# Attention blocks written out without a loop; the fifth chunk's turning and the inverse rows move to the pair's logit banks, and the scores two halves on stand behind the turning

**Profile.** How to read it: one execution, slowest core, us unless ns; L and a number is a source line. 1 busy time by engine, 2 the same in 40 slices (tenths; PEclk the granted TensorE clock), 3 DMA queues, 4 the chain that set the end, 5 groups by cost and what they waited for, 6 DMA issues and landing times. The chain is left out here.

```text
span 3918.0 us, 52920 instructions
## 1 busy us (share of the span) xinstructions
PE 3080.9 (79%) x18254; PEld 1614.2 (41%) x18255; DVE 1239.9 (32%) x2223; ACT 679.0 (17%) x1518; POOL 365.5 (9%) x387
## 2 busy tenths in 40 slices
PE   3999998688875955999998648757778939969892
PEld 1454454688761432333333123335554523323330
DVE  3313322566655342111110161125553341101114
ACT  2211211111111110000000031126663100000002
POOL 0000000222211000000000211111110000000002
PEclk8999999788987977999999769879999969989996
DMA  5411100322226335788978440031110069987884
GB/s 194 135 34 54 41 24 28 112 66 78 77 84 247 124 150 191 313 314 352 404 295 338 164 163 26 28 118 40 39 39 29 34 247 384 386 345 283 342 332 155
DMA packets 152808, 667.36 MB, mean 170 GB/s; under 512 B 26128, under 2 KB 62128, under 8 KB 121936
## 3 DMA queue, kind: packets, MB, share of 16 engines
q1 hardware_dynamic: 123568, 540.05, 35.9%
q0 software_dynamic: 19504, 72.03, 4.8%
q10 hardware_dynamic: 9584, 53.19, 3.3%
HBM read 595.84 MB, written 69.39 MB: 170 GB/s over the span
## 5 line engine op out<-in xcount | busy, mean ns | idle before, releaser
L1671 PE MATMUL bank<-w,xT 128*64 (+1 forms) x3392 | 754.2, 602 | 60.2 <-DMA w<-in_moe_w 43.4
L490 PE MATMUL bank<-aT,w 128*128 128x512 f32 (+1 forms) x1344 | 499.2, 534 | 8.0 <-DVE short L658 5.9
L1671 PEld LDWEIGHTS bank<-w,xT 128*64 128x64 f32 x3392 | 248.3, 139 | 526.7 <-issue 517.8
L1691 PE MATMUL bank<-w,hT 128*64 (+1 forms) x1696 | 383.0, 605 | 41.5 <-issue 41.3
L490 PEld LDWEIGHTS bank<-aT,w 128*128 128x128 f32 x1344 | 265.4, 198 | 237.9 <-issue 222.1
L1763 DVE TENSOR_TENSOR h<-h,bank 128x512 f32<-128x512 f32 x53 | 36.4, 687 | 792.9 <-PE bank L1671 792.9
L1691 PEld LDWEIGHTS bank<-w,hT 128*64 128x64 f32 x1696 | 122.7, 139 | 300.3 <-issue 300.3
L1973 PE MATMUL bank<-at_w_in,aT 128*128 128x512 f32 x416 | 192.3, 625 | 3.0 <-PEq L116 3.0
L2162 PE MATMUL bank<-eye,probs 128*128 128x128 f32 x640 | 102.0, 291 | 43.4 <-ACT probsT L2225 43.3
L1647 PE MATMUL bank<-eye,x 128*128 128x128 f32 x440 | 65.6, 295 | 82.0 <-DMA x<-moe_x,idx_block 58.2
L1973 PEld LDWEIGHTS bank<-at_w_in,aT 128*128 128x128 f32 x416 | 83.6, 203 | 106.2 <-issue 106.2
(11 more groups left out here) (332 smaller groups left out, 4068.5 us busy)
## 6 DMA issues: line engine op xcount, KB each, us to landing
w<-in_moe_w SPq DMA_DIRECT2D x180, 2048.0 KB, 14.3
ada_w<-in_ada_w SPq DMA_DIRECT2D x48, 1024.0 KB, 8.9
moe_y<-y ACTq DMA_DIRECT2D x53, 512.0 KB, 11.4
w<-in_moe_w ACTq DMA_DIRECT2D x12, 2048.0 KB, 23.5
w<-in_ab_w_in SPq DMA_DIRECT2D x28, 512.0 KB, 3.9
moe_y<-zero POOLq DMA_DIRECT2D x1, 8192.0 KB, 26.7
moe_x<-a SPq DMA_DIRECT2D x13, 512.0 KB, 2.6
at_w_in<-in_at_w_in SPq DMA_DIRECT2D x3, 2048.0 KB, 17.0
```

Of the source, the lines that this page charges most:

```text
L490: mm = pe.matmul(k.bank[3 * s + n][:, 0:width], w[j][:, c, :], aT[:, c, at:at + width], start=(c == 0), stop=(c == KC - 1))
L1671: mm = pe.matmul(k.bank[UP[half]][u * UNIT:(u + 1) * UNIT, :], xT[:, c, u * UNIT:(u + 1) * UNIT], w13[:, r if u else ds(buf[0], 1), half, ...
L1691: mm = pe.matmul(k.bank[Y[half]][u * UNIT:(u + 1) * UNIT, :], hT[:, c, u * UNIT:(u + 1) * UNIT], w2[:, r if u else ds(buf[0], 1), at:at + ...
```

**Starting point.**

| | before |
|---|---|
| median of the times | 3917.81 us |
| the profiled execution's own time | 3919.7 us |
| its span | 3918.0 us |
| mean granted clock of TensorE over the span | 0.894 |
| TensorE / VectorE / ScalarE busy, share of the span | 79% / 32% / 17% |
| attention: first score, end of the last store | 2616.4 us, 2977.0 us |
| in 2790 to 2977 us: TensorE busy, granted clock | 147.60 of 187 us, 0.96 |
| ... VectorE, ScalarE busy | 107.97, 116.81 us |
| TensorE's waits for ScalarE's copies of turned probabilities (L2162) | 43.3 us in 61 waits, longest 1.4 |
| TensorE's first wait for the band mask's load | 18.2 us |
| eight turnings in a row, then the two of the fifth chunk | 1.09 us, 0.44 us |
| VectorE's copy of the fifth chunk (L2291), mean | 424 ns |

**Computes.**

```python
def mixer_c(a_lat, a_ctx, rows, cols, w_in, sink, w_out, ctx_out):
    ...
    def block(start):
        qb = lax.dynamic_slice_in_dim(q, start, Q_BLOCK, axis=1)
        kb = lax.dynamic_slice_in_dim(kp, start, span, axis=1)
        vb = lax.dynamic_slice_in_dim(vp, start, span, axis=1)
        ...
        valid = ((jnp.abs(qpos[:, None] - kpos[None, :]) <= WINDOW)
                 & (kpos[None, :] >= 0) & (kpos[None, :] < L))
        return sink_attend(qb, (kb, kc), (vb, vc), (valid, None), sink_g)

    o = lax.map(block, jnp.arange(L // Q_BLOCK) * Q_BLOCK)

def sink_attend(q, k_parts, v_parts, masks, sink_g):
    ...
    p = jax.nn.softmax(jnp.concatenate(logits + [sink_col], axis=-1), axis=-1)
    ...
        term = jnp.einsum('bkgqs,bskd->bqkgd', p[..., off:off + n].astype(vp.dtype), vp)
```

**Modification.** The loop over passes is written out, so that the two halves at the head of each pass are no longer apart from the halves before them. The fifth chunk's turning goes to the first logit bank of its half, and the inverse rows to the second logit bank of the pair's second half; banks 6 and 7 take five fills a pair where they took eight. The scores of half `m + 2` are issued behind the turning of half `m` (and, in the second half, behind the inverse rows), and wait in addition for VectorE's copy of the fifth chunk and ScalarE's copy of the rows. VectorE copies the fifth chunk ahead of the maxima. The loads at the entry are reordered, and the context values have a semaphore of their own. GpSimd's part keeps its work and loses its loop.

```diff
...
     def fill(m, r):
-        return 8 * (m // 2) + 3 * (m % 2) + r
-
-    def wait_fill(pe, n, f):
-
-        g, x = (f - 2) // 8, (f - 2) % 8
+        return 5 * (m // 2) + (2 * (m % 2) + r if r < 2 else 4)
+
+    def turned_bank(m, r):
+
+        return k.bank[6 + fill(m, r) % 2]
+
+    def late_bank(m):
+        return logit_banks(m)[0]
+
+    def rows_bank(m):
+        return logit_banks(m)[1]
+
+    def wait_fill(pe, f):
+
         if f < 2:
-            pe.wait_ge((r_copied, o_taken)[f], primed(n * KM))
-        elif x == 6:
-            pe.wait_ge(r_copied, primed(n * KM + g + 1))
-        elif x == 7:
-            pe.wait_ge(o_taken, primed(n * KM + g + 1))
-        elif x % 3 == 2:
-            pe.wait_ge(pt_dve, primed(n * M + 2 * g + x // 3 + 1))
+            return
+        g, x = (f - 2) // 5, (f - 2) % 5
+        if x == 4:
+            pe.wait_ge(o_taken, primed(g + 1))
         else:
-            pe.wait_ge(pt_act, primed(n * 2 * M + 4 * g + 2 * (x // 3) + x % 3 + 1))
+            pe.wait_ge(pt_act, primed(4 * g + x + 1))
 
     @block.sync
     def _(sp):
+        def load(b):
+            u = b % 2
+            sp.dma_start(q[u][:].rearrange("p c n -> p (c n)"), dr["att_q"][b]).then_inc(blk_in[u], 16)
+            sp.dma_start(kw[u][:].rearrange("p t h n -> p t (h n)"), dr["att_k"][b:b + 3].rearrange("t p n -> p t n")).then_inc(blk_in[u], 16)
+            sp.dma_start(band[u][:], dr["const_band"][b]).then_inc(blk_in[u], 16)
+            sp.dma_start(vw[u][:], dr["att_v"][b:b + 3].rearrange("t p n -> p t n")).then_inc(blk_in[u], 16)
+
+        sp.dma_start(sink[:], dr["at_sink"].to_broadcast([P, ATT_H])).then_inc(ctx_in, 16)
         for t in range(CT):
             sp.dma_start(kc[:, :, t * P:(t + 1) * P], dr["att_k"][LT + 2 + t].rearrange("p (h n) -> p h n", h=KVS)).then_inc(ctx_in, 16)
-        sp.dma_start(vc[:], dr["att_v"][LT + 2:].rearrange("t p n -> p t n")).then_inc(ctx_in, 16)
-        sp.dma_start(sink[:], dr["at_sink"].to_broadcast([P, ATT_H])).then_inc(ctx_in, 16)
-
-        def load(b, u):
-            sp.dma_start(q[u][:].rearrange("p c n -> p (c n)"), dr["att_q"][ds(b, 1)].rearrange("a p n -> p (a n)")).then_inc(blk_in[u], 16)
-            sp.dma_start(kw[u][:].rearrange("p t h n -> p t (h n)"), dr["att_k"][ds(b, 3)].rearrange("t p n -> p t n")).then_inc(blk_in[u], 16)
-            sp.dma_start(vw[u][:], dr["att_v"][ds(b, 3)].rearrange("t p n -> p t n")).then_inc(blk_in[u], 16)
-            sp.dma_start(band[u][:], dr["const_band"][ds(b, 1)].rearrange("a p n -> p (a n)")).then_inc(blk_in[u], 16)
-
-        for u in R2:
-            load(u, u)
+        load(0)
+        sp.dma_start(vc[:], dr["att_v"][LT + 2:].rearrange("t p n -> p t n")).then_inc(vc_in, 16)
+        load(1)
         early.load(sp)
-        with sp.Fori(1, PASSES) as i:
-            for u in R2:
-
-                sp.wait_ge(o_ready, primed((i - 1) * KM + (u + 1) * KVS))
-                load(i * 2 + u, u)
+        for b in range(2, LT):
+
+            sp.wait_ge(o_ready, primed((b - 1) * KVS))
+            load(b)
 
     @block.tensor
     def _(pe):
-        pe.wait_ge(ctx_in, primed(64))
+        pe.wait_ge(ctx_in, primed(48))
         pe.wait_ge(ones_set, primed(1))
 
-        def scores(n, m):
-            u, kv, c = m // PAIRS, (m % PAIRS) // 2, m % PAIRS
-            b = logit_banks(m)
-            pe.wait_ge(p_ready, primed(n * M + m - 1 if m >= 2 else n * M))
-            if m % PAIRS == 0:
-                pe.wait_ge(blk_in[u], primed(n * 64 + 64))
+        def scores(m):
+            block, kv, c = m // PAIRS, (m % PAIRS) // 2, m % PAIRS
+            u, b = block % 2, logit_banks(m)
+            if m >= 2:
+                pe.wait_ge(p_ready, primed(m - 1))
+                pe.wait_ge(pt_dve, primed(m - 1))
+                pe.wait_ge(r_copied, primed((m - 1) // 2))
+            if c == 0:
+                pe.wait_ge(blk_in[u], primed(block // 2 * 64 + 64))
             rows = [slice(HD * h, HD * h + HD) for h in R2]
             pe.matmul(b[2][:, 0:C], q[u][rows[0], c, :], kc[rows[0], kv, :], start=True, stop=True).then_inc(ctx0_ready, 1)
             pe.matmul(b[1][:, 0:W], q[u][rows[1], c, :], kw[u][rows[1], :, kv, :], start=True, stop=True)
             pe.matmul(b[0][:, 0:W], q[u][rows[0], c, :], kw[u][rows[0], :, kv, :], start=True, stop=True)
 
-            pe.wait_ge(ctx0_ready, primed(n * M + m + 1))
+            pe.wait_ge(ctx0_ready, primed(m + 1))
             pe.matmul(b[2][:, C:2 * C], q[u][rows[1], c, :], kc[rows[1], kv, :], start=True, stop=True).then_inc(s_ready, 1)
 
-        def turn(n, m):
-            for r in range(3):
-                f = fill(m, r)
-                wait_fill(pe, n, f)
-                for h in ((r,) if r < 2 else R2):
-                    pe.wait_ge(p_ready, primed(n * M + m + 1))
-                    for c in (range(4) if r < 2 else (4,)):
-                        at = c * P if r < 2 else h * P
-                        mm = pe.transpose(k.bank[6 + f % 2][:, at:at + P], pr[m % 2][:, h, c * P:(c + 1) * P], k.eye[:])
+        def turn(m):
+            pe.wait_ge(p_ready, primed(m + 1))
+            for h in R2:
+                wait_fill(pe, fill(m, h))
+                for c in range(4):
+                    mm = pe.transpose(turned_bank(m, h)[:, c * P:(c + 1) * P], pr[m % 2][:, h, c * P:(c + 1) * P], k.eye[:])
                 mm.then_inc(turned, 1)
-
-        def output(n, m):
+            for h in R2:
+                mm = pe.transpose(late_bank(m)[:, h * P:(h + 1) * P], pr[m % 2][:, h, 4 * P:5 * P], k.eye[:])
+            mm.then_inc(turned, 1)
+
+        def inverse_rows(m):
+            pe.wait_ge(diag_ready, primed(m + 1))
+            for h in R2:
+                mm = pe.matmul(rows_bank(m)[HD * h:HD * h + HD, 0:2 * P], ones[:], dg[m // 2 % 2][:, h, :, :], start=True, stop=True)
+            mm.then_inc(r_ready, 1)
+
+        def output(m):
             g = m // 2
-            u, kv = g // KVS, g % KVS
-            f = fill(m, 3)
-            wait_fill(pe, n, f)
-            pe.wait_ge(diag_ready, primed(n * M + m + 1))
-            for h in R2:
-                mm = pe.matmul(k.bank[6 + f % 2][HD * h:HD * h + HD, 0:2 * P], ones[:], dg[g % 2][:, h, :, :], start=True, stop=True)
-            mm.then_inc(r_ready, 1)
-            f = fill(m, 4)
-            wait_fill(pe, n, f)
-            to = k.bank[6 + f % 2]
-            pe.wait_ge(pt_act, primed(n * 2 * M + 2 * m + 2))
-            pe.wait_ge(pt_dve, primed(n * M + m + 1))
+            u, kv = g // KVS % 2, g % KVS
+            wait_fill(pe, fill(m, 4))
+            to = turned_bank(m, 4)
+            pe.wait_ge(pt_act, primed(2 * m + 2))
+            pe.wait_ge(pt_dve, primed(m + 1))
+            if m == 1:
+                pe.wait_ge(vc_in, primed(16))
             for c in range(5):
                 for h in R2:
                     v = vw[u][:, c, kv * HD:(kv + 1) * HD] if c < 3 else vc[:, c - 3, kv * HD:(kv + 1) * HD]
@@ -2183,27 +2191,29 @@
                                    start=(c == 0), stop=(c == 4))
             mm.then_inc(o_ready, 1)
 
-        with pe.Fori(0, PASSES) as n:
-            scores(n, 0)
-            scores(n, 1)
-            for m in range(M):
-                if m + 2 < M:
-                    scores(n, m + 2)
-                turn(n, m)
-                if m % 2:
-                    output(n, m)
+        scores(0)
+        scores(1)
+        for m in range(M):
+            turn(m)
+            if m % 2:
+                inverse_rows(m)
+            if m + 2 < M:
+                scores(m + 2)
+            if m % 2:
+                output(m)
 
     @block.scalar
     def _(act):
-        act.wait_ge(ctx_in, primed(64))
-
-        def exponentials(n, m):
+        act.wait_ge(ctx_in, primed(48))
+
+        def exponentials(m):
             s, x = m % 2, small[m % 2]
             b = logit_banks(m)
-            act.wait_ge(max_ready, primed(n * M + m + 1))
-
-            act.wait_ge(turned, primed(3 * (n * M) + 3 * (m - 1) if m >= 2 else n * (3 * M)))
-            act.wait_ge(inv_ready, primed(n * M + m - 1 if m >= 2 else n * M))
+            act.wait_ge(max_ready, primed(m + 1))
+            if m >= 2:
+
+                act.wait_ge(turned, primed(3 * (m - 1)))
+                act.wait_ge(inv_ready, primed(m - 1))
             nc.scalar.activation(x["sink_part"][:], x["sink_part"][:], ACT.Exp)
             for h in R2:
                 nc.scalar.activation(pr[s][:, h, 0:W], sm[s][:, h, :], ACT.Exp, bias=x["neg_max"][:, h:h + 1],
@@ -2212,48 +2222,48 @@
                                          bias=x["neg_max"][:, h:h + 1], scale=SCALE, accum_out=x["sum_ctx"][:, h:h + 1])
             e.then_inc(p_ready, 1)
 
-        with act.Fori(0, PASSES) as n:
-            exponentials(n, 0)
-            for m in range(M):
-                if m + 1 < M:
-                    exponentials(n, m + 1)
-                for h in R2:
```

(133 more changed lines are left out.)

**Estimate beforehand.** It took a nearly serial chain of waits per attention pair as the bound: thirty-one periods of 13.8 us are 428, with both ends about 444, 83 more than before. It predicted 4000 us, between 3972 and 4035.

**After the run.** The edit cost 3.5% of the run time.

The changed kernel takes 4055.49 us (4054.96 to 4057.41) where the kernel before, beside it, takes 3917.28: a ratio of 1.0352, 95% interval 1.0336 to 1.0368. It is 138 us slower. The prediction was 4000 us, between 3972 and 4035; the direction is right and the size is not.

A forecast was written before the change was run, and what follows sets the result against it.

The forecast's parts named there:

- The ring: In each attention pair, second scores wait for ScalarE's copy of the inverse rows, so steps run serially: 7.7 us, then 5.7.
- The pair at full clock: Attention pair's period: 7.7 us to the second scores, 5.7 after, about 0.4 for hops; 13.8 us against 10.27 before.
- hops: Passing from engine to engine within an attention pair, put at about 0.4 us per pair.
- The two ends of the attention: About 8 us before the first turning and 8 for the last pair, added to thirty-one pair periods.
- The clock: TensorE's granted clock falling in the longer waits of the attention; it could add some time, no size given.
- The openings of a pass: Four waits for first exponentials at pass heads, 28.2 us in all; unrolling removes three, about 21 us.
- An earlier start: At the kernel's entry, the context's earlier start takes 1 to 2 us off.
- The other side: Rows copied before second scores are due: pair stays 10.27 us, only openings go, about 3896 us; faster by over 0.2%: 0.05.

**Why the prediction was right in its direction and wrong in its size.**

The main cause of the measured 138 us is that the scores two halves on are issued behind the turning. With that, nearly all of a pair's work stands in one ring, a chain of waits from engine to engine that comes back to its start once per pair, and the waits in the ring halve TensorE's clock for a part of each pair. The move of the banks asks for this order: the fifth chunk of half `m` is turned into the bank that also takes the scores of half `m + 2`.

The attention's lengths split the loss. With the loop alone written out, and scores ahead of the turning as before, it takes 332.8 us, 27.8 less than the 360.6 of before. The changed kernel with 32 turnings that nothing reads added to each pair, which keep TensorE at work and at full clock, takes 437.9: the ring costs 105.1 us. The changed kernel itself takes 495.1: the fall of the clock costs 57.2 more. Together that is 134.5 us, which is what the attention grew by. The whole times, 3917.3, 3895.6, 3996.8 and 4055.5 us, move by much the same steps (-21.7, +101.2, +58.7).

The order alone, with the banks of before, makes 4063.5 us of the written-out loop's 3895.6; there the ring closes by another wait, that of the fifth chunk for a bank that ScalarE's copy frees. In the changed kernel it closes by the wait for ScalarE's copy of the inverse rows: with the scores still behind the turning, but the rows in banks 6 and 7 and the second scores ahead of them, 96 of the 160 us between written-out loop and changed kernel come back, and 64 stay.

- **The ring: right.** The prediction had the second scores of a pair wait for ScalarE's copy of the inverse rows, that for the exponentials of the next half, and those for scores issued only behind the turning. The trace shows just these releases, 7.60 us from the first scores to the second where 7.7 were summed. With the rows in banks 6 and 7 and the second scores ahead of them, so that this wait is gone, the second scores come 4.84 us behind the first and the kernel took 3959.3 us.
- **The pair at full clock: right within 4%.** The sum was 13.8 us a pair; with TensorE kept at work it takes 13.35, without the 0.4 put down for hops. The two ends of the attention were put at 16 us without a row for them; 437.9 us less 31 pairs of 13.35 leaves 24. The first miss is 14 us too much over 31 pairs, the second 8 too little; so it is in part luck that 4000 us lies so near the 3996.8 measured at full clock.
- **The clock: the step that failed.** The second scores and the output products were taken over at the 1.4 and 2.3 us that they take in the kernel before, where the granted clock in a pair is 1.00; a lower clock was named as something that "could add some" and had no term in the sum. The rows gave reason for one: in a pair of 13.8 us TensorE was going to stand idle for about 5, since a pair of before keeps it busy for 8.62. In the trace of the changed kernel it is idle for 2.40 us, works for 0.65, is idle for 1.80, and comes back at 0.50. The second scores and the output products take 6.30 us in such a pair and 3.66 when TensorE is kept at work. Over all pairs the clock costs 2.0 us each (15.35 against 13.35) and 59 us of the whole time (4055.5 against 3996.8 with TensorE kept at work), and that is what lifted the result above the forecast 4000. The Trainium skill, in "TensorE: Matmul & The Clock Gate", section "HAM oscillation — how this bites in real kernels", tells of a loop whose every round waits for a transfer long enough for the clock to drop, so that the price is paid in every round. The trace agrees, with waits for other engines in that place: the clock falls anew from pair to pair and averages 0.82 over 300 us, where the kernel before has 0.95.
- **The openings of a pass: right.** About 21 us were expected from three of the four waits for the first exponentials at the head of a pass; with the loop alone written out the kernel is 20.7 us faster by the medians (95% interval about 14 to 27) and 27.7 by the two profiled spans.
- **An earlier start: wrong, and small.** One to two us were to come from the reordered loads. From the first load issued to the first score it was 11.1 us (2605.33 to 2616.44) and is 11.6 (2602.56 to 2614.14). The block's semaphore still counts all four loads, and the first score still waits for the last of them, now the window's values (18.8 us of waiting, where the band mask's load ended 18.2).
- **The other side**, a copy of the rows that comes before the second scores are due, did not happen; its price of 3896 us is what the written-out loop alone gives, where no scores wait for such a copy.

That TensorE comes back at the half clock was to be seen in the trace of the kernel before, at the second opening of a pass: ahead of its wait of 8.51 us the granted clock is 1.00, behind it 0.50, and the scores there take 2.43 us up to the turning (2716.33 to 2718.76), as long as the second scores of the changed kernel. The lines, and the windows in front of the wait and behind it (window: us, busy of TensorE, its weight loads, VectorE, ScalarE and GpSimd; then the granted clock, DMA share and GB/s):

```profile
2716.33 0.79 PE L2147 MATMUL bank<-k_ctx,q 64*128 64x256 f32 x1 [8.51 <-ACT probs L2211]
...
2718.76 2.55 PE L2162 MATMUL bank<-eye,probs 128*128 128x128 f32 x10
```

```profile
2704.00:2708.00 4.00, 3.82 (x30) 2.69 (x26) 0.42 (x1) 0.00 (x0) 0.00 (x0) 1.00 0.31 82
...
2716.00:2718.00 2.00, 1.67 (x7) 1.50 (x8) 0.49 (x3) 2.00 (x10) 0.62 (x1) 0.50 0.00 0
```

Not settled is why pairs of 14.8 and 15.9 us alternate: the clock comes back earlier in the shorter ones (there the output products take 2.74 us, 2730.37 to 2733.11, where the longer ones take 3.87), and nothing was tried on that. That order and banks together cost 160 us against the written-out loop (3895.6 to 4055.5) is shown; which other order of ScalarE's work would open the ring without moving the scores was not tried.

**What to carry to other kernels.**

When a buffer is shared to save a bank, follow the new wait through the program order of the engine that gives it free: a copy that stands behind that engine's next large piece of work closes a ring, and the sum of the ring's steps is the new period. Then look where TensorE will be idle in that ring, and price its own steps behind those waits at the half clock too, not only at the lengths of the dense kernel. Independent work issued ahead of a turning fills such waits; moving it behind cost 168 us here with the banks of before (3895.6 to 4063.5), and the moved banks gave 8 back (4063.5 to 4055.5).

**What the runs showed of the hardware.**

In the changed kernel TensorE's granted clock goes from 1.00 to 0.50 in a pair behind waits of 2.40 and 1.80 us with 0.65 us of work between them, while in the kernel before, where no wait within a pair is longer than 1.4 us, it stays at 1.00 over the pair. The longest wait of a pair does not tell it alone: in the kernel with the inverse rows in banks 6 and 7 one pair with a wait of 2.17 us runs at 1.00 throughout, and the next, with one of 2.24, at 0.87 in the mean. Thirty-two added turnings a pair that compute nothing anyone reads, 3.9 us of busy time, brought the granted clock over 2620 to 2920 us from 0.82 to 0.99 and made the changed kernel 59 us faster.
